# One transpose for the meta probabilities of four heads, half the filler at the start, and a second place for raw expert weights

### Which function is being tuned?

```python
u = rms_norm(h) * g
z = u @ w_in + b_in                         # q, k, v, pool input, 2 x 1024 gates
ya = attention(q, k, v) @ w_attn_out        # 8 query heads on 2 kv heads, chunks of 64; each query sees
                                            # its chunk, the chunk before, and the 16 meta keys, with a sink
yp = pool_mixer(p) @ w_pool_out             # means of 2, 4, 8, 16 tokens less the token
mixed = sigmoid(gz[0]) * ya + sigmoid(gz[1]) * yp
h = h + mixed @ w_o
t = rms_norm(h) * g_ffn                     # router: best of 4 groups, best 2 of its 4 experts
y = sum over the 2 chosen of 16 experts of (silu(t @ w_gate) * (t @ w_up) * gate) @ w_down
out = rms_norm(h + y) * g_fin
```

### What was edited?

Five things are done together. (1) In attention the normalised meta probabilities of four head pairs go side by side into `prob_m` (64 columns) and are transposed at once; a mask (`C_SLOT`) spreads the 64 rows over the four head pairs on the way out of the bank, and the meta values are repeated four times to match. (2) The filler at the start is 20 transposes in place of 40. (3) The meta tokens are scaled and rounded before the first weight block's low part and before a square on ScalarE. (4) Raw expert weights have two places, for even and odd experts; expert 1 is loaded when the last `w_o` product is done, and each later load waits for the split two experts back. (5) Around the start of the expert stage ScalarE rounds three blocks of the first expert before the last tile's gate exponents, VectorE's first split waits until the second gather's indices are ready, the router's weights load later, and some small buffers move.

```diff
...
@@ -202,14 +205,18 @@
         count, begin, cols3, tiles, half_tiles, rounded, v_part = (
             small(272, 1), small(273, 1), small(274, 3), small(277, 1), small(278, 1), small(279, 1), small(280, 1))
-        ew_raw = at("ew_raw", [P, NEC, 1024], F32, M0 + 8192)
+        EVEN = (M0 + 10240) // 4096
+        assert EVEN * 4096 == M0 + 10240 and M0 + 10240 + NEC * 4096 <= C0
+        ew_raw = at("ew_raw", [P, EVEN + NEC, 1024], F32, 0)
         xg = at("xg", [P, 2, D], F32, 24576)
         x_hi = at("x_hi", [P, 2, KT, P], F32R, 32768)
         x_lo = at("x_lo", [P, 2, KT, P], F32R, 40960)
         y_sb = at("y_sb", [P, 2, D], F32, 49152)
-        ew_hi = at("ew_hi", [P, 2 * NEC, 1024], F32R, 57344)
-        ew_lo = at("ew_lo", [P, 2 * NEC, 1024], F32R, 57344 + 49152)
         assert 57344 + 2 * 49152 <= M0
+        HI_AT, LO_AT = 57344 // 4096, (57344 + 49152) // 4096
+
+        def ew_block(n):
+            return ew_raw[:, ds(n, 1), :].rearrange("p o n -> p (o n)")
         sg = at("sg", [P, 2, DE], F32, C0 + 13888)
         ha = at("ha", [P, 2, DE], F32, C0 + 13888 + 2048)
         he = at("he", [P, 2, DE], F32, C0 + 3648)
...
@@ -365,27 +372,33 @@
             load_blocks(2, NPROJ + NGATE + 2)
             sp.wait_ge(att_lo, NCH)
             sp.dma_start(wo_raw[:], A["w_o"].rearrange("k p n -> p k n")).then_inc(wo_in, 16)
-            sp.dma_start(w_r[:], A["w_router"]).then_inc(rest_in, 16)
             sp.dma_start(gffn[:], A["g_ffn"].partition_broadcast(P)).then_inc(rest_in, 16)
             load_blocks(NPROJ + NGATE + 2, NBLK)
+            sp.wait_ge(mixed, KT)
+            sp.dma_start(w_r[:], A["w_router"]).then_inc(rest_in, 16)
             def store_rows(i):
                 sp.wait_ge(h_ready, i + 1)
                 sp.dma_start(acc_d.ap()[i * P:(i + 1) * P, :], h[:, i % 2, :]).then_inc(h_stored[i % 2], 16)
                 if i == 0:
                     sp.dma_start(acc_d.ap()[SEQ:SEQ + P, :], h[:, 0, :]).then_inc(h_stored[0], 16)
+                if i == TT - 1:
+                    sp.wait_ge(wo_done, TT)
+                    load_expert(1, 0)
                 sp.wait_ge(u2_ready, i + 1)
                 sp.dma_start(u2_d.ap()[i * P:(i + 1) * P, :], u2[:, i % 2, :]).then_inc(u2_stored[i % 2], 16)
                 if i == 0:
                     sp.dma_start(u2_d.ap()[SEQ:SEQ + P, :], u2[:, 0, :]).then_inc(u2_stored[0], 16)
-            def load_expert(e, before):
+            def load_expert(e, base, freed=None):
                 for c in range(NEC):
-                    if before is not None:
-                        sp.wait_ge(ew_lo_ready, before * NEC + (c + 1))
+                    if freed is not None:
+                        sp.wait_ge(ew_lo_ready, freed + (c + 1))
+                        sp.wait_ge(ew_in[c], e * 16)
                     src, k = (A["w_gu"], c) if c < GUC else (A["w_d"], c - GUC)
-                    sp.dma_start(ew_raw[:, c, :], src[ds(e, 1)].rearrange("o p (k n) -> p (o k) n", n=1024)[:, k, :]).then_inc(ew_in[c], 16)
+                    sp.dma_start(ew_block(base + c),
+                                 src[ds(e, 1)].rearrange("o p (k n) -> p (o k) n", n=1024)[:, k, :]).then_inc(ew_in[c], 16)
             for i in range(TT):
                 m = NBLK + i
@@ -395,13 +408,14 @@
                 sp.dma_start(raw[:, m % 2, :], A["x"][i]).then_inc(blk_loaded[m % 2], 16)
                 if i == 1:
                     sp.wait_ge(wo_lo_ready, KT)
-                    load_expert(0, None)
+                    load_expert(0, EVEN)
                 if i >= 1:
                     store_rows(i - 1)
             store_rows(TT - 1)
-            with sp.Fori(1, NE) as e:
-                load_expert(e, e - 1)
+            with sp.Fori(1, NE // 2) as r:
+                load_expert(r * 2, EVEN, r * (2 * NEC) - 2 * NEC)
+                load_expert(r * 2 + 1, 0, r * (2 * NEC) - NEC)
             sp.wait_ge(plan_ready, 1)
@@ -432,7 +446,7 @@
                 for _ in range(n):
                     nc.tensor.transpose(bk(3)[:, 0:P], ident, ident)
-            keep_warm(WARM)
+            keep_warm(WARM // 2)
             def turn_u(hf, k, b):
@@ -529,7 +543,8 @@
             pe.wait_ge(zeroed, 1)
-            nc.tensor.transpose(bk(5)[0:META, 0:P], z[:, ZV, PAD:CHUNK], ident).then_inc(vm_turned, 1)
+            pe.wait_ge(vrep_ready, 1)
+            nc.tensor.transpose(bk(5)[0:NQT * META, 0:P], v_rep[:].rearrange("p t m -> p (t m)"), ident).then_inc(vm_turned, 1)
             pe.wait_ge(vm_ready, 1)
             def scores(f, s):
@@ -551,8 +566,7 @@
                 after(pe, ptm_ready, f)
                 for t in range(NQT):
                     nc.tensor.transpose(bk(2)[:, t * P:(t + 1) * P], prob[:, s, t, 0:2 * CHUNK], ident)
-                    last = nc.tensor.transpose(bk(3)[0:META, t * P:(t + 1) * P], prob[:, s, t, 2 * CHUNK:KEYS], ident)
-                last.then_inc(p_turned, 1)
+                nc.tensor.transpose(bk(3)[0:NQT * META, 0:P], prob_m[:, s, :, :].rearrange("p t m -> p (t m)"), ident).then_inc(p_turned, 1)
             def attend(f, s):
                 pe.wait_ge(pt_ready, f + 1)
@@ -719,7 +733,7 @@
             def three(dst, hi, lo, slot, cols, first, last_):
-                wh, wl = (w[:, ds(slot * NEC + cols[0], 1), cols[1]].rearrange("p o n -> p (o n)") for w in (ew_hi, ew_lo))
+                wh, wl = (ew_block(slot * NEC + (first_block + cols[0]))[:, cols[1]].bitcast(F32R) for first_block in (HI_AT, LO_AT))
                 mm(dst, hi, wh, start=first, stop=False)
                 mm(dst, hi, wl, start=False, stop=False)
                 return mm(dst, lo, wh, start=False, stop=last_)
@@ -824,10 +838,10 @@
             fn(st[:, 2, 3:5], st[:, 1, 3:5], ACT.Sqrt).then_inc(rt_ready, 1)
             round_block(0, 1)
             round_block(1, 1)
-            square_x(4)
             act.wait_ge(params_in, 16)
             act.wait_ge(meta_ready, 1)
             fn(u_hi[:, :, 0:META], meta_g[:], ACT.Copy).then_inc(meta_hi_ready, 1)
+            square_x(4)
             for k in range(KT):
                 u_hi_step(0, k, 4 + k % 4)
                 if k in (1, 3, 5):
@@ -860,7 +874,7 @@
             act.wait_ge(vm_turned, 1)
-            fn(v_meta[0:META, :], bk(5)[0:META, 0:P], ACT.Copy).then_inc(vm_ready, 1)
+            fn(v_meta[0:NQT * META, :], bk(5)[0:NQT * META, 0:P], ACT.Copy).then_inc(vm_ready, 1)
             def copy_v(f, s):
                 act.wait_ge(v_turned, f + 1)
@@ -954,6 +968,15 @@
                     blend(KT - 1, 1, None)
+            def keep_ew_hi(before, j, part):
+
+                for c in range(*part):
+                    act.wait_ge(ew_in[c], before * 16 + 32)
+                    if c == part[0]:
+                        after(act, gu_done if c == 0 else down_done, j)
+                    out_ = ew_block((before + 1) % 2 * NEC + (HI_AT + c)).bitcast(F32R)
+                    fn(out_, ew_block(before % 2 * EVEN + c), ACT.Copy).then_inc(ew_hi_ready, 1)
+
             for i in range(TT):
                 act.wait_ge(h_ready, i + 1)
                 act.wait_ge(sumsq, 8 + i)
@@ -963,20 +986,14 @@
                 fn(h_t[:, i % 2, 0:4, :].rearrange("p k n -> p (k n)"), bk(4), ACT.Copy).then_inc(ht0_ready, 1)
                 act.wait_ge(ms_ready, 4 + i)
                 fn(st[:, 2, i:i + 1], st[:, 1, i:i + 1], ACT.Sqrt).then_inc(rt_ready, 1)
+                if i == TT - 1:
+                    act.wait_ge(wo_done, TT)
+                    keep_ew_hi(-1, 0, (0, 3))
                 act.wait_ge(gate_in, i + 1)
                 fn(gexp, lg[:, 0:NG], ACT.Exp, bias=negtop[:, 0:1], accum_out=gsum)
                 fn(ratio, second, ACT.Exp, bias=negtop[:, 1:2]).then_inc(gate_exp, 1)
                 if i < TT - 1:
                     fn(st[:, 6, 0:1], par[:, 0:1], ACT.Sqrt)
-
-            def keep_ew_hi(before, j, part):
-
-                for c in range(*part):
-                    act.wait_ge(ew_in[c], before * 16 + 32)
-                    if c == part[0]:
-                        after(act, gu_done if c == 0 else down_done, j)
-                    out_ = ew_hi[:, ds((before + 1) % 2 * NEC + c, 1), :].rearrange("p o n -> p (o n)")
-                    fn(out_, ew_raw[:, c, :], ACT.Copy).then_inc(ew_hi_ready, 1)
             def keep_xt_hi(j, s):
                 act.wait_ge(x_turned, j + 1)
@@ -1019,8 +1036,7 @@
                     keep_ht_hi(j, s)
                     keep_y(j - 1, 1 - s, r - 1 + s)
-            act.wait_ge(wo_done, TT)
-            keep_ew_hi(-1, 0, (0, 4))
+            keep_ew_hi(-1, 0, (3, 4))
             act.wait_ge(u2_stored[0], 16 * (TT // 2 + 1))
             act.wait_ge(u2_stored[1], 16 * (TT // 2))
             keep_ew_hi(-1, 0, (4, NEC))
@@ -1121,11 +1137,11 @@
             inverse_root((3, 5))
             scale_x(2)
             scale_x(3)
-            keep_lo(0, 0)
             dve.wait_ge(params_in, 16)
             dve.wait_ge(meta_turned, 1)
```

(37 more changed lines are left out.)

### What did one profiled run look like?

One profiled execution on the slowest core, in us unless ns is written; L12 is line 12 of the kernel. 1 busy time (PEld: TensorE's weight loads), 2 busy tenths in 40 slices (PEclk: granted clock), 3 DMA queues, 4 the chain that ended last, 5 costly groups with the idle time before them and its releaser, 6 DMA issues.

```text
span 897.5 us, 14455 instructions
## 1 busy us (share of the span) xinstructions
PE 823.5 (92%) x4193; PEld 684.2 (76%) x4194; DVE 440.0 (49%) x865; ACT 401.2 (45%) x664; POOL 199.5 (22%) x264
## 2 busy tenths in 40 slices
PE   6999998999999999999997999986999899999930
PEld 6899997777787777578876888875877788787820
DVE  6512213333342433235547656666668555668516
ACT  7311114555465545311115333353567556657624
POOL 0127803101011100000000011113334434454220
PEclk9999999999999999999999999978999999999975
DMA  8231010212121121284433523316799999989759
GB/s 317 34 104 45 30 66 24 85 56 94 47 93 70 70 72 68 102 317 148 140 117 113 222 105 108 118 54 234 223 309 370 319 264 267 352 255 342 222 97 371
DMA packets 40816, 144.61 MB, mean 161 GB/s; under 512 B 5184, under 2 KB 5568, under 8 KB 40784
## 3 DMA queue, kind: packets, MB, share of 16 engines
q1 hardware_dynamic: 28096, 100.53, 30.0%
q0 software_dynamic: 8208, 26.89, 13.1%
q10 hardware_dynamic: 4480, 16.78, 5.1%
HBM read 108.88 MB, written 35.31 MB: 161 GB/s over the span
## 4 chain that ended last, share of the span: by engine, by line
PE 79%; DMA 8%; DVE 6%; ACT 3%; issue 2%; ACTq 0%; DVEq 0%; SPq 0%; POOL 0%; POOLq 0%
PE bank L448 14%; PE bank L449 14%; PE bank L450 14%; PE bank L723 5%; PE bank L725 5%; PE bank L724 5%; DMA ew_raw<-w_gu 4%; PE bank L642 4%; PE bank L644 3%; PE bank L643 3%; DMA acc_scratch<-y_sb,dest_s 2%; PE bank L541 2%; PE bank L717 2%; PE bank L661 2%; ACT ew_hi L979 1%
## 5 line engine op out<-in xcount | busy, mean ns | idle before, releaser
L448 PE MATMUL bank<-u_hi,w_hi 128*128 128x512 f32 (+2 forms) x496 | 182.1, 367 | 2.3 <-ACT sig L890 2.3
L449 PE MATMUL bank<-u_lo,w_hi 128*128 128x512 f32 (+2 forms) x496 | 179.1, 361 | 0.0
L450 PE MATMUL bank<-u_hi,w_lo 128*128 128x512 f32 (+2 forms) x496 | 177.9, 359 | 0.0
L1413 DVE TENSOR_TENSOR ew_lo<-ew_raw,ew_hi 128x1024 f32 (+1 forms) x96 | 112.8, 1223 | 39.6 <-ACT ew_hi L979 39.1
L979 ACT ACTIVATE ew_hi<-ew_raw 128x1024 f32 (+1 forms) x96 | 96.0, 1055 | 39.6 <-PE bank L725 27.2
L1089 DVE TENSOR_TENSOR w_lo<-raw,w_hi 128x1024 fp32r<-128x1024 f32 x34 | 48.5, 1426 | 118.1 <-ACT w_hi L796 118.1
L448 PEld LDWEIGHTS bank<-u_hi,w_hi 128*128 128x128 f32 x496 | 93.4, 188 | 13.9 <-issue 3.1
L450 PEld LDWEIGHTS bank<-u_hi,w_lo 128*128 128x128 f32 x496 | 93.7, 189 | 11.3
L449 PEld LDWEIGHTS bank<-u_lo,w_hi 128*128 128x128 f32 x496 | 93.7, 189 | 10.0
L723 PE MATMUL bank<-ew_hi,x_hi 128*128 x192 | 78.9, 411 | 5.2 <-DVE x_lo L1417 4.8
L725 PE MATMUL bank<-ew_hi,x_lo 128*128 x192 | 77.0, 401 | 0.0
(11 more groups left out here) (247 smaller groups left out, 1536.1 us busy)
## 6 DMA issues: line engine op xcount, KB each, us to landing
ew_raw<-w_gu SPq DMA_DIRECT2D x64, 512.0 KB, 8.0
raw<-w_seq SPq DMA_DIRECT2D x34, 512.0 KB, 3.3
ew_raw<-w_d SPq DMA_DIRECT2D x32, 512.0 KB, 7.3
sig_scratch<-sig ACTq DMA_DIRECT2D x16, 512.0 KB, 2.6
sig<-sig_scratch ACTq DMA_DIRECT2D x8, 1024.0 KB, 5.1
acc_scratch<-h SPq DMA_DIRECT2D x9, 512.0 KB, 2.6
u_scratch<-u SPq DMA_DIRECT2D x9, 512.0 KB, 2.9
x_in<-x SPq DMA_DIRECT2D x8, 512.0 KB, 6.8
```

The source lines that it names most:

```text
L448: mm(dst, wh, hi[:, cols], start=first, stop=False)
L449: mm(dst, wh, lo[:, cols], start=False, stop=False)
L450: return mm(dst, wl, hi[:, cols], start=False, stop=last_)
L1413: v.tensor_tensor(w[1], ew_raw[:, c, :], w[0].bitcast(F32), ALU.subtract).then_inc(ew_lo_ready, 1)
```

### What were the times without the change?

| | |
|---|---|
| time, median of 3 | 900.04 us (899.79 to 902.28) |
| profiled execution | 899.34 us, span 897.5 us |
| TensorE busy | 823.5 us (92%) |
| VectorE, ScalarE, GpSimd busy | 440.0, 401.2, 199.5 us |
| HBM read and written | 108.88 and 35.31 MB |
| chain that ended last | TensorE 79%, DMA 8%, VectorE 6%, ScalarE 3% |

### Did it help?

New time over old: 0.9964, so close to no change.

The kernel after the change takes 898.0 us (894.62 to 902.65), the kernel before on the same chip 900.73 us (898.16 to 906.2): a ratio of 0.9964 with a 95% interval of 0.9949 to 0.9979, or 3.2 us less (1.9 to 4.6). That is faster by a third of a per cent. 8.0 us less was forecast, and 898.0 lies above the range of 887 to 897.5.

What follows compares the result with a forecast made beforehand. TensorE was taken to set the pace in attention and, except for its `he` waits, in the expert stage. The terms -5.3 - 4.2 + 0.3 + 1.2 gave -8.0 us, so 892 us, range 887 to 897.5 us.

Steps and rivals of the forecast that it cites:

- In the expert stage TensorE is the limit again, except where it waits for VectorE's `he`: Expert stage: TensorE limits except 4.5 us in four `he` waits; expert 1's earlier load removes nearly all, booked as -4.2 us.
- Attention, 5.3 us for 48 transposes at 0.11 each: Attention stage: three fewer TensorE transposes in each of 16 chunks, 0.11 us each, save 5.3 us, all on the path.
- The added VectorE work: Attention stage: VectorE's extra work has TensorE's gate products around it and should stay hidden.
- First stage, +1.5 us for a lower clock behind half the filler and -0.3 for the reordered meta tokens: First stage: 20 instead of 40 fillers cost 1.5 us through a lower clock, less 0.3 for reordered meta tokens: +1.2 us.
- VectorE's first weight split, held until the second gather's indices are ready, +0.3 us: Start of expert stage: holding VectorE's first split until the second gather is under way may cost 0.3 us before the first product.
- GpSimd's second copy: Start of expert stage: GpSimd's 2.99 us copy at 608.80 returns to its usual 0.19 us, off the path.
- The way to the other side: Before experts: early load delays first gather some 6 us, `he` waits stay, clock costs 4 us: 903 us; slower given 0.06.

### Why was the prediction wrong?

**The main cause.** The second place for raw weights removed the long waits for late weights, and its computed address gave the same amount back in small pieces. A tile is 128 gathered tokens, and its length runs from the start of its token transposes to that of the next tile's. Before, three of the 14 tiles at a change of expert were long, 10.74, 13.80 and 10.88 us instead of 10.11, together 5.1 us too much; after, none is. But each of the 14 became 0.33 us longer (10.11 to 10.44), 4.6 us in all, and the sum of the 14 went only from 146.62 to 146.17 us. With the added source address alone made constant, by a branch ahead of the wait, the changed kernel took 894.65 us instead of 898.0 (0.9917 of the kernel before instead of 0.9964, with 95% intervals that only touch) and its tiles 10.12 us. With every address of the split constant it took 888.34 us. The attention part alone, with nothing of the second place, took 897.48 us, the same as the whole change.

Point by point:

- **The step that failed: "In the expert stage TensorE is the limit again, except where it waits for VectorE's `he`".** The prediction booked the removed waits for `he` (the gated product that VectorE hands to TensorE, late where raw weights came late) as -4.2 us of time, and the 14 tiles got 0.5 us shorter. The waits did go, from 4.5 to 0.2 us, and for the forecast reason: with fixed addresses and one raw place they were 7.0 us and five tiles were long, with two places 0.5 us. But TensorE isn't the limit at a change of expert. TensorE's work for a tile is 9.35 us, and the tile takes 10.11 before the change: the down product frees the place of the second three blocks, ScalarE rounds, VectorE subtracts for 3.50 us and then computes `x_lo` (1.22) and `h_lo` (0.41), and the next down product waits for `h_lo`. The wait was in the profile before, as 3.8 us in nine under the name "issue", and after it is 9.3 us in 15. What lengthens this loop lengthens every change of expert. The three long tiles were 5.1 us too long, more than their waits, and the clock is part of that: the longest tile before, 13.80 us, held a wait of 2.29 us, and TensorE's granted clock was 0.88 over it, so part of it ran at 1.2 GHz instead of 2.4; after the change no tile of the 14 is long and the granted clock from 640 to 847 us is 1.00.
- **What the prediction left out of the change.** It counted transfers and waits, and not that a raw block's address became a computed one. This term, 4.6 us, stood at nothing. By the code it is one register instruction more per split block on ScalarE and on VectorE, run after the wait is released: in the chain of waits two steps of 0.11 us on ScalarE's sequencer where one was. The two engines stand in series in the loop, so both delays count: at one change ScalarE started 0.13 us later after the transposes, and VectorE 0.23 later after ScalarE. In the kernel before, a source address computed from a register lengthened the tile by 0.16 us only, with an added step of 0.07 us on each sequencer; so the price of the instruction isn't one number for every place, though taking it out of the changed kernel brought back all of the 0.33.
- **Attention, 5.3 us for 48 transposes at 0.11 each: right.** A chunk went from 14.34 to 14.0 us, and attention is 4.9 us shorter. The added VectorE work stayed hidden: the chunk lost what three transposes had taken.
- **First stage, +1.5 us for a lower clock behind half the filler and -0.3 for the reordered meta tokens: mis-sized, it is 0.** The lower clock did come: the first 16 transposes of tokens took 3.24 us at a granted clock of 0.58 instead of 1.96 at 1.00. But the first product started at 17.47 instead of 17.75 us, since the part that VectorE has to give came sooner, and attention started at 145.14 instead of 145.20. What was lost lay ahead of a wait that ended no later.
- **VectorE's first weight split, held until the second gather's indices are ready, +0.3 us: 0.** TensorE stands idle between the first tile's transposes and the first product for 2.76 us, and did for 2.75. GpSimd's second copy fell from 2.99 to 0.18 us, as forecast, off the path. The long copy, from 608.80 to 611.79, lay inside and ended with VectorE's split, which ran from 608.26 to 611.75. The Trainium skill's page "SBUF — State Buffer", section "Who interferes with whom", says that an operation of VectorE with two inputs in SBUF contends with one of GpSimd that reads SBUF; the trace agrees, 2.99 us beside the split and 0.18 without it.
- **The way to the other side, a collision of the early load with the last row store: there, but not on the path.** The first gather's index copy waited for the last row store until 600.99 us, some 1.2 us beyond its indices. It delayed no product of the experts: TensorE opened the first tile right behind ten filler transposes, without a wait, and did so at 607.82 us, against 607.88 with the attention part alone, where nothing is loaded early.

**What stays open.** Attention -4.9, long tiles -5.1 and addresses +4.6 are -5.4 us; -3.2 us (-4.6 to -1.9) was measured. The attention part alone falls short in the same way, -3.7 us (-5.9 to -1.5) where its trace shows 4.9, so the rest, one to two us, isn't the second place's. In the profiled execution of the kernel after a scatter near the end took 9.23 us instead of 5.91; with the final gain's load moved away it took 6.36, and the time was 897.64 us beside 898.0. That isn't the main cause; a us or so of the rest can lie there. The last router products took 3.58 us after and 1.93 in the profiled execution before, but 3.57 with the attention part alone, so that difference isn't the second place's either. It is TensorE's clock: over them the granted clock was 0.50 in the kernel after and with the attention part alone, and 1.00 in the kernel before. That profiled execution paid elsewhere: its second expert tile took 10.96 us at a granted clock of 0.84, the same tile of the kernel after 9.35 at 1.00. Over these two places the profiles differ by next to nothing in sum. Why the low clock fell in other places was not tried.

### What carries over to other kernels?

When a buffer gets a second home, count what its address costs: an address computed from a loop's register is work for the sequencer behind the wait, and it stands on the path wherever engines hand a block on in series; choose by a branch ahead of the wait and keep the addresses constant (898.0 to 888.3 us here). An "issue" wait in front of a matmul is to be opened like any other: look which engine's result it needs and when that ended (0.39 us before it, here). And compare the length of a step with its busy work on the engine that seems to be the limit (10.11 against 9.35 us) before a removed wait is booked as a gain.

### What did the runs show of the hardware?

- One register instruction more for an operand's address showed as a step of 0.11 us more on ScalarE's sequencer in the kernel after (two where one was in the chain of waits), and as one of 0.07 us on ScalarE's and on VectorE's where the kernel before had a computed source. A change of expert, with ScalarE and VectorE in series, got 0.16 us longer by it in the kernel before and 0.33 us in the kernel after; with no computed address left in the split it is 9.58 us, 0.86 shorter than 10.44.
- A branch more on the parity, ahead of the waits, showed no cost: with it and the source constant the tile was 10.12 us, as before the change.
- A doubled DMA share in the stretch before the experts (0.31 to 0.62) went with one row store that held up a copy of indices by 1.2 us, and with no later product.
- The same wait cost more where TensorE's clock fell around it. With one raw place, constant addresses and the attention part, two tiles held a wait for `he` of 2.16 and 2.24 us: one took 12.09 us at a granted clock of 1.00, the other 13.55 at 0.87. Sixteen small router products took 1.93 us at a granted clock of 1.00 (2.4 GHz) and 3.58 at 0.50 (1.2 GHz).
